# One 512-column product for both halves of the activations, with VectorE adding the two halves of the PSUM bank

### What is the reference?

```python
# first block
h = rmsnorm(x, norm_attn);  proj = h @ w_in               # q, k and v of three kinds of attention
x = x + concatenate([o_a, o_b, o_c], -1) @ w_out
h = rmsnorm(x, norm_mlp)
u = h @ w_up                                              # 2048 -> 2 * 5632
a, g = split(conv3(u) + conv_b)
x = rmsnorm(x + (silu(g) * a) @ w_down, norm_final)
# second block
n = rms_norm(h, attn_norm)
c_q, c_kv, k_r, x_r, y_r, ga, gr = split_columns(n @ w_in)
y_attn = mla_branch(c_q, c_kv, k_r, ...)                  # low-rank q and kv, 16 heads, @ w_attn_o
y_rnn = rglru_branch(x_r, y_r, ...)                       # convolution, gated recurrence, @ w_rnn_o
h = h + (sigmoid(ga) * y_attn + sigmoid(gr) * y_rnn) @ w_out
h = h + peer_ffn(rms_norm(h, ffn_norm), ...)              # 128 experts of 16384 per position, gathered
h = h + sigmoid(rms_norm(h, ple_norm) @ w_ple_gate) * (p @ w_ple_proj)
return rms_norm(h, final_norm)
```

### Which lines change?

For a product of `linT` that has a `wide` bank, the high weight tile multiplies high and low activations in one product of 512 columns into the whole bank; the low weight tile multiplies the high activations in one of 256 columns into the bank's first half, as before. The two halves of the bank then have to be added. For products whose result is added to the residual (`res`), VectorE adds them to it one after the other, each by an instruction of its own. For the others a new step `fold` lets VectorE sum the halves into a buffer in SBUF (a ring of two), which the evacuation then reads in place of PSUM; the bank is free when the fold is done. In the stage with the products of `w_ga`, `w_attn_o`, `w_gr`, `w_rnn_o`, and in that of `w_peer_q`, the ring is `None`, so that these 80 products of 16 weight tiles each stay as they were; the residual product of the former stage is made wide.

```diff
-    H = hcat[:, :, 0, :], hcat[:, :, 1, :]
+    H = hcat[:, :, 0, :], hcat[:, :, 1, :], hcat
...
+    FB = [None]
...
     def linT(srcs, x, xk, kind, n=0, ks=None, made=None, **more):
         s = PP.next()
-        L = {"id": new(), "form": "T", "kind": kind, "n": n, "x": x, "xk": xk, "o": [s.ap[:, 0:S]],
+        L = {"id": new(), "form": "T", "kind": kind, "n": n, "x": x, "xk": xk, "o": [s.ap[:, 0:S]], "wide": s.ap if kind == "res" or FB[0] else None,
...
                 L["end"] = [("used", p)]
+                b = None
+                if kind != "res" and FB[0]:
+                    b = FB[0].next()
+                    step("fold", L, list(b.free))
+                    L["end"], L["o"], s.free = [("fold", L["id"])], [b.ap], [("fold", L["id"])]
                 L["xt"] = xt[n] if kind in ("res", "pg") else None
                 step("evac", L, 0)
-                s.free = [("fr" if kind in ("fy2", "pg", "cmpkv") else "ev", L["id"], 0)]
+                (b or s).free = [("fr" if kind in ("fy2", "pg", "cmpkv") else "ev", L["id"], 0)]
...
+    FB[0] = Ring([Slot(al(S)) for _ in range(2)])
...
+    FB[0] = None
...
                 if L["form"] == "T":
+                    o = L["o"][0] if L["wide"] is None else L["wide"][:, 0:S]
                     for j in range(nk):
                         n = L["ks"][k0 + j]
                         q.wait_ge(*done(L["xk"][n]))
-                        for c, d in THREE:
-                            ins = e.matmul(o, lhsT=a[c][:, j * 128:(j + 1) * 128], rhs=L["x"][d][:, n, :],
-                                           start=k0 + j + c + d == 0, stop=k0 + j == last and c == 1)
+                        begin, end = k0 + j == 0, k0 + j == last
+                        w = [x[:, j * 128:(j + 1) * 128] for x in a]
+                        if L["wide"] is None:
+                            for c, d in THREE:
+                                ins = e.matmul(o, lhsT=w[c], rhs=L["x"][d][:, n, :], start=begin and c + d == 0,
+                                               stop=end and c == 1)
+                        elif end:
+                            e.matmul(o, lhsT=w[1], rhs=L["x"][0][:, n, :], start=False, stop=False)
+                            ins = e.matmul(L["wide"], lhsT=w[0], rhs=L["x"][2][:, n, :, :], start=begin, stop=True)
+                        else:
+                            e.matmul(L["wide"], lhsT=w[0], rhs=L["x"][2][:, n, :, :], start=begin, stop=False)
+                            ins = e.matmul(o, lhsT=w[1], rhs=L["x"][0][:, n, :], start=False, stop=False)
                     ins.then_inc(*P.up(("used", p)))
...
             elif kind == "res":
                 q.wait_ge(*done(L["end"][i]))
                 q.wait_ge(*done(L["xt"]))
-                e.tensor_tensor(XT[:, n, :], o, XT[:, n, :], ALU.add).then_inc(*V.up(ev))
+                e.tensor_tensor(XT[:, n, :], o, XT[:, n, :], ALU.add).then_inc(*V.up())
+                q.wait_ge(*V.now())
+                e.tensor_tensor(XT[:, n, :], L["wide"][:, S:2 * S], XT[:, n, :], ALU.add).then_inc(*V.up(ev))
...
+            elif k == "fold":
+                L, before = s[1], s[2]
+                q.wait_ge(*done(("used", L["parts"][-1][0])))
+                for x in before:
+                    q.wait_ge(*done(x))
+                e.tensor_reduce(L["o"][0], L["wide"].rearrange("p (c t) -> p t c", c=2), AX, ALU.add
+                                ).then_inc(*V.up(("fold", L["id"])))
```

More of the change, by code:

```diff
@@ L565, in program @@
         f = al(16 * S, f32r).rearrange("p (k c t) -> p k c t", c=2, t=S)
-        FF.append(Slot((f[:, :, 0, :], f[:, :, 1, :])))
+        FF.append(Slot((f[:, :, 0, :], f[:, :, 1, :], f)))
     FF = Ring(FF)
+    FB[0] = Ring([Slot(al(S)) for _ in range(2)])
     CA = Ring([Slot(al(S)) for _ in range(6)])
@@ L659, in program @@
     go(roped(halved(D["w_kr"], 0), H, n4, kp, [], lambda i, key: kp_key.append(key)))
-    Lq = lcat[:, 0:6, 0, :], lcat[:, 0:6, 1, :]
-    Lk = lcat[:, 6:10, 0, :], lcat[:, 6:10, 1, :]
+    Lq = lcat[:, 0:6, 0, :], lcat[:, 0:6, 1, :], lcat[:, 0:6, :, :]
+    Lk = lcat[:, 6:10, 0, :], lcat[:, 6:10, 1, :], lcat[:, 6:10, :, :]
     step("lambda")
@@ L749, in program @@
     yq = al(32 * S, f32r).rearrange("p (k c t) -> p k c t", c=2, t=S)
-    OQ, YQ = (oq[:, :, 0, :], oq[:, :, 1, :]), (yq[:, :, 0, :], yq[:, :, 1, :])
+    OQ, YQ = (oq[:, :, 0, :], oq[:, :, 1, :], oq), (yq[:, :, 0, :], yq[:, :, 1, :], yq)
+    FB[0] = None
     GB = Ring([Slot(nrm[:, i * S:(i + 1) * S]) for i in range(2)])
@@ L1136, in tensor_program @@
                         q.wait_ge(*done(x))
-                o, last = L["o"][i], L["kt"] - 1
+                last = L["kt"] - 1
                 if L["form"] == "T":
+                    o = L["o"][0] if L["wide"] is None else L["wide"][:, 0:S]
                     for j in range(nk):
@@ L1141, in tensor_program @@
                         q.wait_ge(*done(L["xk"][n]))
-                        for c, d in THREE:
-                            ins = e.matmul(o, lhsT=a[c][:, j * 128:(j + 1) * 128], rhs=L["x"][d][:, n, :],
-                                           start=k0 + j + c + d == 0, stop=k0 + j == last and c == 1)
+                        begin, end = k0 + j == 0, k0 + j == last
[10 more added lines that the diff above has]
+                            ins = e.matmul(o, lhsT=w[1], rhs=L["x"][0][:, n, :], start=False, stop=False)
                     ins.then_inc(*P.up(("used", p)))
                 else:
-                    w = L["cols"]
+                    w, o = L["cols"], L["o"][i]
                     for j in range(nk):
```

### What did one profiled run look like?

The page is one execution under the profiler, slowest core; times in us unless marked ns, Lnnn a source line. Parts: engine busy times, 40 slices in busy tenths (PEclk is TensorE's granted clock), DMA queues, the critical chain, the costliest instruction groups (busy, mean ns, idle before and its releaser), DMA issues.

```text
span 4280.5 us, 52747 instructions
## 1 busy us (share of the span) xinstructions
PE 3068.0 (72%) x21552; PEld 2832.8 (66%) x21552; DVE 2707.1 (63%) x4271; ACT 1463.3 (34%) x2246; POOL 1198.1 (28%) x804
## 2 busy tenths in 40 slices
PE   7999999999999889999999899999810000000037
PEld 6886889999999889889999888777710000000027
DVE  3454467666666667775555679888845665665674
ACT  3333345444444456654444434444310000000023
POOL 0000000000000000000000155656568888788730
PEclk8897999999999999999999999999955555555569
DMA  4432345555555444445555588888856777777753
GB/s 145 152 123 73 100 127 171 187 185 180 189 179 184 128 128 146 142 139 165 185 183 182 172 285 307 308 291 314 309 215 238 278 275 253 259 281 258 264 226 109
DMA packets 227440, 859.99 MB, mean 201 GB/s; under 512 B 33853, under 2 KB 44509, under 8 KB 194302
## 3 DMA queue, kind: packets, MB, share of 16 engines
q1 hardware_dynamic: 161662, 520.90, 37.4%
q0 software_dynamic: 65536, 335.72, 21.4%
HBM read 837.58 MB, written 18.92 MB: 200 GB/s over the span
## 4 chain that ended last, share of the span: by engine, by line
PE 52%; POOL 20%; DVE 13%; issue 4%; ACT 3%; DMA 2%; ACTq 0%; DVEq 0%; POOLq 0%
PE ps L1143 40%; POOL t L1998 10%; PE ps L1152 7%; POOL t L1990 7%; DVE spl L1649 4%; DMA t<-in_peer_v,t 2%; POOL t L1981 2%; PE ps L1241 1%; PE ps L1166 1%; ACT sph L1408 1%; PE ps L1269 1%; DVE t L1951 1%; DVE t L1925 1%; POOL spl L1973 1%; DVE t L1668 1%
## 5 line engine op out<-in xcount | busy, mean ns | idle before, releaser
L1649 DVE TENSOR_TENSOR spl<-raw,sph 128x1024 fp32r<-128x1024 f32 (+3 forms) x940 | 1125.6, 1205 | 639.2 <-ACT sph L1408 638.2
L1143 PE MATMUL ps<-hcat,sph 128*128 128x256 f32 x7872 | 1469.1, 289 | 49.6 <-DVE spl L1649 18.2
L1143 PEld LDWEIGHTS ps<-hcat,sph 128*128 128x128 f32 x7872 | 1248.5, 195 | 76.8 <-DVE hcat L1673 27.4
L1408 ACT ACTIVATE sph<-raw 128x1024 fp32r<-128x1024 f32 (+3 forms) x972 | 978.7, 1019 | 753.0 <-PE ps L1143 511.3
L1143 PE MATMUL ps<-hcat,spl 128*128 128x256 f32 x3936 | 1124.3, 286 | 0.0
L1981 POOL DMA_INDIRECT t<-in_u_rest,t x256 | 310.4, 1213 | 2643.2 <-ACT t L1525 2438.6
L1951 DVE SCALAR_TENSOR_TENSOR t<-t 128x2048 f32<-128x2048 f32 x254 | 597.4, 2352 | 379.3 <-DMA t<-in_peer_v,t 369.7
L1143 PEld LDWEIGHTS ps<-hcat,spl 128*128 128x128 f32 x3936 | 766.5, 195 | 0.0
L1319 PE MATMUL ps<-cst,t 128*128 128x128 f32 x32 | 9.6, 379 | 922.7 <-DVE t L1951 922.7
L1319 PEld LDWEIGHTS ps<-cst,t 128*128 128x128 f32 x32 | 5.4, 176 | 925.3 <-DVE t L1951 923.2
L1143 PE MATMUL ps<-t,sph 128*128 128x256 f32 x3360 | 610.1, 283 | 9.1 <-DVE spl L1649 6.5
(11 more groups left out here) (217 smaller groups left out, 2253.9 us busy)
## 6 DMA issues: line engine op xcount, KB each, us to landing
raw<-in_u_dense SPq DMA_DIRECT2D x192, 512.0 KB, 5.9
raw<-in_w_up SPq DMA_DIRECT2D x176, 512.0 KB, 4.1
raw<-in_w_down SPq DMA_DIRECT2D x80, 512.0 KB, 4.0
raw<-in_w_in SPq DMA_DIRECT2D x52, 512.0 KB, 4.2
raw<-in_w_xr SPq DMA_DIRECT2D x32, 512.0 KB, 3.7
raw<-in_w_yr SPq DMA_DIRECT2D x32, 512.0 KB, 3.8
raw<-in_w_ga SPq DMA_DIRECT2D x32, 512.0 KB, 3.6
raw<-in_w_attn_o SPq DMA_DIRECT2D x32, 512.0 KB, 3.6
```

Of the source, the lines that this page charges most:

```text
L1143: ins = e.matmul(o, lhsT=a[c][:, j * 128:(j + 1) * 128], rhs=L["x"][d][:, n, :], start=k0 + j + c + d == 0, stop=k0 + j == last and c == 1)
L1408: e.activation(spl_ap[p["spl"]][0][:, 0:p["n"]], raw_ap[p["raw"]][:, 0:p["n"]], ACT.Copy).then_inc(*A.up(("hi", s[1])))
L1649: e.tensor_tensor(l[:, 0:p["n"]], raw_ap[p["raw"]][:, 0:p["n"]], h[:, 0:p["n"]].bitcast(fp32), ALU.subtract).then_inc(*V.up(("lo", s[1])))
```

### How long did it take before?

| | before |
|---|---|
| time, median of 3 runs | 4272.94 us (4260.87 to 4278.06) |
| the profiled execution | 4282.47 us, span 4280.5 us |
| TensorE products (PE) | 3068.0 us busy, 72%, 21,552 products |
| weight loads of TensorE (PEld) | 2832.8 us busy, 66% |
| VectorE (DVE) | 2707.1 us busy, 63% |
| ScalarE (ACT) | 1463.3 us busy, 34% |
| GpSimd (POOL) | 1198.1 us busy, 28% |
| products of `linT` (line 1143) | 7872 + 3936 + 3360 + 1680 = 16,848 |
| chain that ended last | PE 52% (line 1143: 40%), POOL 20%, DVE 13% |

### What happened to the run time?

The edit cost 1.8% of the run time.

The changed kernel takes 4356.09 us (median, 4353.64 to 4361.75) against 4275.07 us before in the same comparison: 1.0184 times as long, 95% interval 1.0166 to 1.0203. It is 81 us slower where about 30 us faster was forecast.

A forecast was written before the change was run, and what follows sets the result against it. TensorE was taken to set the pace for most of the first 2,450 us. Saving 58 us and giving back 25 to 30 left about 30 us: 4,242 us predicted, between 4,215 and 4,288.

The forecast's parts named there:

- A fixed 13 ns saved for each weight tile: In the 4,336 wide tiles: no columns saved, only a fixed 13 ns each, 58 us if TensorE were the limit throughout.
- 61 us of VectorE's time for the second adds and 150 us for the folds: VectorE's added work: 144 residual adds of 0.42 us, and about 220 folds at 0.69 us, most fitting beside TensorE.
- 25 to 30 of these 58 us: Part of the saving given back, as TensorE waits at times for a split or a score; about 30 us left.
- VectorE's slack: In the up-projection and woven stretch, folds and later evacuations use nearly all of it; VectorE was busy 348 of 500 us.
- ScalarE's evacuation, which had run beside VectorE's low split: Claimed to come after the fold, which stands before it in an order VectorE can't leave; no separate size given.
- The strongest way to the other side: Folds make VectorE's chain the limit in up-projection and woven stretch; loss passes gain, about 4,300 us; slower was given 0.14.

### Why was the prediction wrong?

The main cause: a fold by VectorE was put between TensorE and the evacuation in the stage where attention and the recurrence are woven between the products, and there VectorE and ScalarE already wait for each other. That stage grew from 392 to 461 us, 69 of the 71 us between the two profiled spans. With the products of that stage alone put back to 256 columns and no fold, the kernel took 4286.4 us, against 4356.1 with the change and 4276.0 before it.

- A fixed 13 ns saved for each weight tile, 58 us in all: this was too large. The 13 ns came from the spacing of a stream of 512-column products with the activations stationary (0.227 us) against one of 256-column products (0.120 us). Alternating products of 512 and 256 columns took 0.353 us for a tile, not the 0.347 of that sum, against 0.36 before; in one residual product the tile took 0.353 us before and 0.352 after. The feed-forward block holds 2,112 of the 4,336 wide tiles; at 13.3 ns it would have won 28 us, and it won 9.3 us, a third of that. In this block of the changed kernel the product behind a wide one starts 0.233 us after it (median), where the row of equal products gave 0.227.

- The Trainium skill, "TensorE: Matmul & The Clock Gate", section "Back-to-back issue gap", gives for isolated products the column time at 2.4 GHz plus 2.5 ns, and says that streams of weight loads and products keep another pace. By the isolated figure the change would save 2.5 ns for each tile, an estimate of 11 us in all. The rows here are streams and do not agree with the 2.5 ns: 0.120 us for 256 columns is 13 ns over their 0.107 us.

- 61 us of VectorE's time for the second adds and 150 us for the folds: this was right, with 61.1 us and 152.1 us.

- That VectorE's new work would give back 25 to 30 of these 58 us was the step that failed; some 70 us were lost in the woven stage alone. No sum stood behind the 25 to 30 us. The fold was priced by the time VectorE works on it, and the stage by VectorE's slack, of which the folds were said to use nearly all. The slack was not used up: VectorE was idle for 108 of the 392 us of that stage, the folds took 49 us, and VectorE is busy only 328 of 461 us with them. The wait cost more than the work: with products of 256 columns there and a pass of the fold's size on VectorE that no evacuation waited for, the kernel took 4313.3 us, 27 us over the one without folds in the stage; with a reduction of 0.16 us in the fold's place that the evacuation had to wait for, it took 4330.4 us, 44 us over it; with both, and still products of 256 columns, 4357.2 us, 71 us over it. The work makes about 27 us of the loss and the wait about 44, to some 10 us, since single times of one kernel lie 8 to 21 us apart; the second includes the 12 us that its small reductions add to VectorE.

- The prediction did say that ScalarE's evacuation, which had run beside VectorE's low split, would come after the fold. It did not follow the chain on from there. In the changed kernel's trace ScalarE waits 127 us for folds in four lines of that stage (33 us for TensorE in the same lines before), VectorE then waits for ScalarE's copies, exponentials and splits, and TensorE waits 48 us for a bank that the next fold frees. Each engine keeps its order, so what stands behind a wait comes later too.

- TensorE's clock goes with the loss. Its idle time in the stage rose from 31 to 83 us, the granted clock fell from 0.97 to 0.92, and it was busy 17 us longer for fewer products. After one wait of 5.1 us it ran at 0.50, the lower of its two levels (1.2 GHz). The Trainium skill, "TensorE: Matmul & The Clock Gate", section "A second HAM failure mode: psum-queue depth-cycling", tells of a bf16 kernel in which short idle times between groups of products, with cycling through PSUM banks, let the clock oscillate; this trace agrees, with waits for banks and 0.92 against 0.97. No run here separates what the clock cost from what the waits cost.

- The strongest way to the other side was named as VectorE's chain limiting "the up-projection and the woven stretch", with 4,300 us. The woven stage bore it out, by more than that, though through waits and not through a full VectorE; the up-projection did not: the feed-forward block got 9.3 us shorter, with TensorE busy all but 9 of 780 us before. Yet ScalarE waits there too: ahead of the 88 evacuations of the up-projection it waited 121 us for TensorE before and 187 us for folds after. What differs, as the kernel reads, is that long runs of products come one after the other through five banks (three in the woven stage), and nothing TensorE does depends soon on what is evacuated; no run changed the number of banks.

- The end of the kernel was left out. In the last gated product TensorE's squares for the next norm wait for each result in order; with the fold in the chain that stage grew from 137.2 to 146.7 us, and TensorE's wait for ScalarE's squares from 12.0 to 24.2 us; the stage stayed as long when the products of the woven stage alone were put back. This takes back what the feed-forward block won. So the change without its worst stage wins nothing: it took 1.0021 times as long as the kernel before, 10 us more, of which these two stages explain one or two. That part is read from the traces and was not taken away by a run of its own.

What stays open: how much of the wait's 44 us comes from the bank that is held longer and how much from ScalarE's queue, and where the other 8 or 9 us of the 10 lie. All eight banks are in use, so no run has more of them.

### What carries over to other kernels?

A step put between a producer and its reader costs its wait as well as its work: ask which engine the reader waited for before, which in-order queue it waits for now, and who waits for the reader. An engine that is 70% busy is not one with 30% free where it takes turns with another. Here such a fold did no harm where products run in long rows through five banks, and did the harm where each result soon feeds another product.

A saving per instruction must be taken from the mix that will run: the spacing of a row of equal products did not hold for a row of unequal ones.

### What did the runs show of the hardware?

The spacing of the same 256-column products in the kernel before is not one number: 0.120 us near 1302 us in the feed-forward block (0.36 us for three) and 0.118 us in the residual product at 2330 us (0.353 us for three), both at full granted clock. This difference is as large as what the wide product saves; no run here tells what it comes from.

A reduction of 512 to 256 columns cost VectorE the same from PSUM (684 ns in the changed kernel's woven stage) as from SBUF (680 ns with products of 256 columns and a pass that no evacuation waited for; it read 256 columns twice each).
